# The overflow branch ahead of the last combine, and an end in four pieces

**Trace summary.** How to read it: one execution, slowest core, us unless ns; L and a number is a source line. 1 busy time by engine, 2 the same in 40 slices (tenths; PEclk the granted TensorE clock), 3 DMA queues, 4 the chain that set the end, 5 groups by cost and what they waited for, 6 DMA issues and landing times.

```text
span 1329.8 us, 18106 instructions
## 1 busy us (share of the span) xinstructions
PE 1206.0 (91%) x6766; PEld 591.5 (44%) x6766; DVE 391.4 (29%) x1027; ACT 192.6 (14%) x362; POOL 20.2 (2%) x32
## 2 busy tenths in 40 slices
PE   5999999999699999998888999898888989998885
PEld 5888777688633333332233333332332333333221
DVE  2605799612422113211111322111111222211112
ACT  1222233200211102111001101100011110011001
POOL 0001010100000000000000000000000000000000
PEclk9999999899779999999999999999999999999998
DMA  9944321265259999999999999999999999999994
GB/s 283 278 149 121 101 95 64 87 266 202 83 207 413 417 418 418 418 418 418 418 417 417 417 419 418 418 418 418 418 417 417 416 417 419 418 418 417 416 417 186
DMA packets 113352, 445.20 MB, mean 335 GB/s; under 512 B 9731, under 2 KB 46947, under 8 KB 80515
## 3 DMA queue, kind: packets, MB, share of 16 engines
q1 hardware_dynamic: 109408, 441.48, 83.2%
q10 hardware_dynamic: 3907, 3.21, 0.8%
HBM read 443.61 MB, written 1.05 MB: 334 GB/s over the span
## 4 chain that ended last, share of the span: by engine, by line
PE 36%; DMA 29%; SPq 21%; DVE 8%; issue 3%; ACT 2%; ACTq 1%; DVEq 0%; POOL 0%; POOLq 0%
DMA ring<-in_w_mlp_dram 29%; SPq L325 21%; PE bank L624 15%; PE bank L430 10%; PE bank L433 5%; DVE over L1110 2%; PE bank L619 1%; PE bank L606 1%; DVE arena L1085 1%; DVE arena L1081 1%; PE bank L693 1%; PE bank L658 1%; PE bank L413 0%; DVE arena L1069 0%; ACT arena L842 0%
## 5 line engine op out<-in xcount | busy, mean ns | idle before, releaser
L624 PE MATMUL bank<-ring,arena 128*64 128x512 f32 x3072 | 704.4, 601 | 63.4 <-DMA ring<-in_w_mlp_dram 63.4
L624 PEld LDWEIGHTS bank<-ring,arena 128*64 128x64 f32 x3072 | 203.0, 137 | 516.8 <-issue 325.2
L1233 DVE TENSOR_TENSOR arena<-bank,b1T 128x256 f32<-128x256 f32 x128 | 53.8, 420 | 625.7 <-PE bank L658 623.3
L430 PE MATMUL bank<-hT,ring 128*128 128x256 f32 x576 | 130.0, 387 | 0.8 <-DVE hT L986 0.8
L430 PEld LDWEIGHTS bank<-hT,ring 128*128 128x128 f32 x576 | 112.2, 195 | 17.2 <-DVE hT L986 1.2
L433 PE MATMUL bank<-ring,hT 128*128 128x256 f32 x320 | 72.1, 386 | 2.2 <-DVE hT L1145 2.2
L901 ACT ACTIVATE arena<-bank 128x512 f32<-128x512 f32 x32 | 19.1, 597 | 362.2 <-PE bank L624 362.1
L433 PEld LDWEIGHTS bank<-ring,hT 128*128 128x128 f32 x320 | 61.5, 194 | 11.1 <-DVE hT L1145 2.6
L619 PE MATMUL bank<-arena 64*128 64x512 f32 x264 | 65.6, 615 | 0.8 <-ACT arena L911 0.8
L606 PEld LDWEIGHTS bank<-slotP,hb 128*128 128x128 bf16 x1536 | 47.7, 99 | 27.1 <-issue 23.5
L606 PE MATMUL bank<-slotP,hb 128*128 128x64 bf16 x1536 | 51.5, 195 | 3.1 <-DVE arena L1217 3.1
(11 more groups left out here) (199 smaller groups left out, 692.6 us busy)
## 6 DMA issues: line engine op xcount, KB each, us to landing
ring<-in_w_mlp_dram SPq DMA_DIRECT2D x384, 1024.0 KB, 22.1
ring<-in_w_in_dram SPq DMA_DIRECT2D x24, 1024.0 KB, 10.1
ring<-in_w_br_attn_dram SPq DMA_DIRECT2D x4, 1024.0 KB, 4.9
ring<-in_w_br_ssm_dram SPq DMA_DIRECT2D x4, 1024.0 KB, 4.9
ring<-in_w_out_dram SPq DMA_DIRECT2D x4, 1024.0 KB, 4.9
xres<-in_x_dram ACTq DMA_DIRECT2D x1, 1024.0 KB, 4.9
out_dram<-hN SPq DMA_DIRECT2D x2, 512.0 KB, 2.7
cst<-shape_constants_dram ACTq DMA_DIRECT2D x1, 736.0 KB, 6.6
```

The costliest lines, as they stand in the source:

```text
L430: last = nc.tensor.matmul(o, w[:, k, a * P:(a + 1) * P], rhs[:, k, :], start=(k == 0), stop=(k == KD - 1))
L624: return nc.tensor.matmul(bank[b][side * CAP:(side + 1) * CAP, :], tokens, w, start=start, stop=stop, skip_group_check=True)
L1233: step(V.tensor_tensor(o.rearrange("p (m s) -> p m s", m=4), bank[b][:, half].rearrange("p (m s) -> p m s", m=4), bias[:, m0:m0 + 4].unsqu ...
```

**Timings so far.**

| | us |
|---|---|
| median of 3 runs | 1324.25 (1319.51 to 1324.43) |
| the profiled execution, its own time | 1331.59 |
| its span in the profile | 1329.8 |
| PE / DVE / ACT / POOL busy in it | 1206.0 / 391.4 / 192.6 / 20.2 |

**Task.**

```python
for l in range(DEPTH):
    x = x + token_mixer(rmsnorm(x, g_mix[l]), ...)
    x = x + moe_ffn(rmsnorm(x, g_ffn[l]), ...)   # top-4 of 32 experts, weighted sum
return rmsnorm(x, g_final)

def rmsnorm(x, g):
    y = x * lax.rsqrt(jnp.mean(x * x, axis=-1, keepdims=True) + NORM_EPS)
    return y * g
```

**Change tried.** The branch now stands ahead of the last four combines on TensorE. In it, each pass runs the common `combine` of the pass before into the accumulating banks 4 to 7, and its own products use banks 0 to 3, so that the branch has no adds of its own. The flag is loaded ahead of the expert loop on TensorE, ScalarE and VectorE. The last combines signal `c_even` and `c_odd` one by one. Adds, squares, scalings and stores each work on quarters of 128 x 512; GpSimd makes the reciprocal root for each token tile by itself. The copy of one element after the branch is gone. The mean's factor 1/1024 goes into the squares (scale 1/32).

```diff
@@ SyncE
-            sp.wait_ge(fin_ready, 1)
-            sp.dma_start(out[0, 0:P, :], hN[:, 0, :]).then_inc(out_done, 16)
-            sp.wait_ge(fin_ready, 2)
-            sp.dma_start(out[0, P:SEQ, :], hN[:, 1, :]).then_inc(out_done, 16)
-            sp.wait_ge(out_done, 32)
+            for q in range(4):
+                t, half = q // 2, slice((q % 2) * 512, (q % 2 + 1) * 512)
+                sp.wait_ge(fin_ready, q + 1)
+                sp.dma_start(out[0, t * P:(t + 1) * P, half], hN[:, t, half]).then_inc(out_done, 16)
+            sp.wait_ge(out_done, 64)
@@ TensorE
+            pe.wait_ge(route_ready, 1)
+            again = pe.value_load(over_i[0:1, 0:1], min_val=0, max_val=1)
             with pe.Fori(0, NE // BODY - 1) as i:
...
-            pe.wait_ge(ys_ready, 1 + NE)
             pe.wait_ge(pw_ready, NE + 1)
-            for q in range(4):
-                combine(q, stop=True).then_inc(c_psum, 1)
-            pe.wait_ge(route_ready, 1)
-            again = pe.value_load(over_i[0:1, 0:1], min_val=0, max_val=1)
             with pe.If(again > 0):
-                pe.wait_ge(c_added, 4)
...
                     for r in range(NPASS - 1):
                         n = e * (NPASS - 1) + (r + 1)
+                        pe.wait_ge(ys_ready, NE + n)
+                        for q in range(4):
+                            last = combine(q)
+                            if q == 2:
+                                last.then_inc(over_even, 1)
+                        last.then_inc(over_odd, 1)
                         pe.wait_ge(over_place, n)
-                        gather(0, 6)
-                        slot_transposes(0, 7).then_inc(over_x, 1)
+                        gather(0, 3)
+                        slot_transposes(0, 2).then_inc(over_x, 1)
...
-                        pe.wait_ge(over_ys, n)
-                        for q in range(4):
-                            last = combine(q, b0=0, start=True, stop=True)
...
+                pe.wait_ge(ys_ready, 1 + NE + NE * (NPASS - 1))
+            pe.wait_ge(ys_ready, 1 + NE)
+            for q in range(4):
+                combine(q, stop=True).then_inc(c_odd if q % 2 else c_even, 1)
@@ ScalarE
+            act.wait_ge(route_ready, 1)
+            again = act.value_load(over_i[0:1, 0:1], min_val=0, max_val=1)
             with act.Fori(0, NE // BODY) as i:
...
-            act.wait_ge(sum_done, 1)
-            for t in range(TT):
-                nc.scalar.activation(hN[:, t, :], xres[:, t, :], ACT.Square, accum_out=stat[:, 30 + t:31 + t]).then_inc(fsq_ready, 1)
+            for q in range(4):
+                act.wait_ge(sum_ready, q + 1)
+                half = slice((q % 2) * 512, (q % 2 + 1) * 512)
+                nc.scalar.activation(hN[:, q // 2, half], xres[:, q // 2, half], ACT.Square, scale=1.0 / 32,
+                                     accum_out=stat[:, 30 + q:31 + q]).then_inc(fsq_ready, 1)
@@ GpSimd
-            pool.wait_ge(fsq_ready, 2)
-            rsqrt_mean(30, TT, D).then_inc(fr_ready, 1)
+            for t in range(TT):
+                pool.wait_ge(fsq_ready, 2 * t + 2)
+                a, b = stat[:, 30 + 2 * t:31 + 2 * t], stat[:, 31 + 2 * t:32 + 2 * t]
+                link(nc.gpsimd.tensor_scalar(a, a, b, EPS, ALU.add, ALU.add))
+                nc.gpsimd.tensor_tensor(a, a, stat[:, 40:41], ALU.pow).then_inc(fr_ready, 1)
@@ VectorE
+            dve.wait_ge(route_ready, 1)
+            again = dve.value_load(over_i[0:1, 0:1], min_val=0, max_val=1)
             with dve.Fori(0, NE // BODY - 1) as i:
...
-            dve.wait_ge(c_psum, 4)
-            add_sums(c_added, SUMS)
-            dve.wait_ge(c_added, 4)
...
-            dve.wait_ge(route_ready, 1)
-            again = dve.value_load(over_i[0:1, 0:1], min_val=0, max_val=1)
             with dve.If(again > 0):
...
-            V.tensor_copy(cnt[:, 0:1], cnt[:, 0:1]).then_inc(sum_done, 1)
-            dve.wait_ge(fr_ready, 1)
+            for q in range(4):
+                dve.wait_ge(c_odd if q % 2 else c_even, q // 2 + 1)
+                x_ = xres[:, q // 2, (q % 2) * 512:(q % 2 + 1) * 512]
+                V.tensor_tensor(x_, x_, bank[SUMS + q][:, :], ALU.add).then_inc(sum_ready, 1)
             dve.wait_ge(gfin_in, 16)
-            for t in range(TT):
-                V.scalar_tensor_tensor(hN[:, t, :], xres[:, t, :], stat[:, 30 + t:31 + t], gfin, ALU.mult, ALU.mult).then_inc(fin_ready, 1)
+            for q in range(4):
+                t, half = q // 2, slice((q % 2) * 512, (q % 2 + 1) * 512)
+                dve.wait_ge(fr_ready, t + 1)
+                V.scalar_tensor_tensor(hN[:, t, half], xres[:, t, half], stat[:, 30 + 2 * t:31 + 2 * t], gfin[:, half],
+                                       ALU.mult, ALU.mult).then_inc(fin_ready, 1)
```

More of the change, by code:

```diff
@@ L235, in encoder_layer @@
         pw_psum = sem("pw_psum"); pw_ready = sem("pw_ready")
-        hb_ready = sem("hb_ready"); res_ready = sem("res_ready"); ys_ready = sem("ys_ready"); c_psum = sem("c_psum"); c_added = sem("c_added")
+        hb_ready = sem("hb_ready"); res_ready = sem("res_ready"); ys_ready = sem("ys_ready"); c_even = sem("c_even"); c_odd = sem("c_odd")
         over_full = sem("over_full"); over_place = sem("over_place"); over_x = sem("over_x"); over_xr = sem("over_xr")
         over_h = sem("over_h"); over_ga = sem("over_ga"); over_sg = sem("over_sg"); over_act = sem("over_act")
-        over_y = sem("over_y"); over_ys = sem("over_ys"); over_c = sem("over_c"); over_added = sem("over_added")
+        over_y = sem("over_y"); over_odd = sem("over_odd")
         over_step = sem("over_step"); over_left = sem("over_left"); over_even = sem("over_even")
-        fsq_ready = sem("fsq_ready"); fr_ready = sem("fr_ready"); fin_ready = sem("fin_ready"); sum_done = sem("sum_done")
+        fsq_ready = sem("fsq_ready"); fr_ready = sem("fr_ready"); fin_ready = sem("fin_ready"); sum_ready = sem("sum_ready")
         def mix_slot(n):
@@ L700, in _ @@
                 expert(NE // BODY - 1, c, c == BODY - 1)
-            pe.wait_ge(ys_ready, 1 + NE)
             pe.wait_ge(pw_ready, NE + 1)
-            for q in range(4):
-                combine(q, stop=True).then_inc(c_psum, 1)
-            pe.wait_ge(route_ready, 1)
-            again = pe.value_load(over_i[0:1, 0:1], min_val=0, max_val=1)
             with pe.If(again > 0):
-                pe.wait_ge(c_added, 4)
-                nc.tensor.transpose(bank[7][:, 0:P], ident, ident).then_inc(over_left, 1)
-                nc.tensor.transpose(bank[7][:, 0:P], ident, ident).then_inc(over_y, 1)
+                pe.wait_ge(ys_ready, 1 + NE)
+                nc.tensor.transpose(bank[2][:, 0:P], ident, ident).then_inc(over_left, 1)
+                nc.tensor.transpose(bank[2][:, 0:P], ident, ident).then_inc(over_y, 1)
                 with pe.Fori(0, NE) as e:
@@ L723, in _ @@
                                 o = spot(m % KD) * CAP
-                                last = nc.tensor.matmul(bank[4 + m // 8][:, o:o + CAP],
+                                last = nc.tensor.matmul(bank[m // 8][:, o:o + CAP],
                                                         ring[:, k, m * P:(m + 1) * P], x32[:, k, :],
@@ L733, in _ @@
                                 o = (k % 2) * D + side * 512
-                                last = half_product(0, side, act32[:, spot(k), :], ring[:, k // 2, o:o + 512],
+                                last = half_product(2, side, act32[:, spot(k), :], ring[:, k // 2, o:o + 512],
                                                     k == 0, k == KD - 1)
@@ L738, in _ @@
                         last.then_inc(over_y, 1)
-                        pe.wait_ge(over_ys, n)
-                        for q in range(4):
-                            last = combine(q, b0=0, start=True, stop=True)
-                            if q == 2:
-                                last.then_inc(over_even, 1)
-                        last.then_inc(over_c, 1)
+                pe.wait_ge(ys_ready, 1 + NE + NE * (NPASS - 1))
+            pe.wait_ge(ys_ready, 1 + NE)
+            for q in range(4):
+                combine(q, stop=True).then_inc(c_odd if q % 2 else c_even, 1)
         @block.scalar
@@ L915, in _ @@
                     expert(i, c)
-            act.wait_ge(route_ready, 1)
-            again = act.value_load(over_i[0:1, 0:1], min_val=0, max_val=1)
             with act.If(again > 0):
@@ L923, in _ @@
                         n = e * (NPASS - 1) + (r + 1)
+                        act.wait_ge(over_even, n)
+                        act.wait_ge(over_odd, n)
                         act.wait_ge(over_x, n)
-                        nc.scalar.activation(slotWT, bank[7][:, 0:256], ACT.Copy)
+                        nc.scalar.activation(slotWT, bank[2][:, 0:256], ACT.Copy)
                         act.wait_ge(over_ga, n)
@@ L929, in _ @@
                         act.wait_ge(over_y, n + 1)
-                        nc.scalar.activation(ysb, bank[0][:, :], ACT.Copy).then_inc(over_ys, 1)
```

(18 more changed lines are left out.)

**After the run.** New time over old: 0.9962, so close to no change.

The changed kernel took 1322.08 us (median of 20 runs) against 1328.45 us for the kernel before (20 runs, the three of the first table among them, 1319.51 to 1331.49). The ratio of the ordinary runs is 0.9962, with a 95% interval of 0.9944 to 0.9981: about 5.0 us (0.0038 x 1328.45) off, and 2.5 to 7.4 us by the interval. Two of the 20 runs of the changed kernel took 3105 and 4471 us and are left out of the ratio; the other 18 lie between 1315.75 and 1327.34 us, with a median of 1320.39. What made the two long isn't shown.

A forecast was written before the change was run, and what follows sets the result against it. Weight transfers were taken to bound the kernel up to the last expert, then a serial end. Adds 1.0, gap 1.74, squares 1.3, scalings 1.2 and store 0.6, less 0.2, gave 5.7 us off: 1318.5 us, range 1314.5 to 1321.5.

The forecast's parts named there:

- a serial end 5.7 us shorter: From the last expert's combines to the span's end: all savings less about 0.2 us given back, 5.7 us or 0.43%.
- the level: Time of the kernel before, from which the saving was subtracted: 1324.25 us, the median of three runs.
- The adds start earlier: Last expert's adds: starting once combines 0 and 1 end, near 1315.6, they run to 1318.1, 1.0 us earlier.
- the skip is hidden: Flag and branch after the adds: skip taken while an engine waits anyhow, so 1.74 us between adds and squares are gone.
- the way to a slower kernel: Ahead of the last combines: TensorE's skip costs several us and the loop fetches worse, about 1328 us; slower got 0.05.
- GpSimd keeps its 1.09 us: Between the last square's accumulator read and the scaling: GpSimd's step stays at 1.09 us, saving nothing.
- The pieces of scaling and store: At the end: two half scalings of 0.62 us replace 2.48 us, 1.2 us off; last 256 KB lands 0.6 us sooner.
- the second store of 512 KB queue behind the first: Final stores of the kernel before: both land after 2.7 us, the second queued behind the first.
- unnamed losses: Four stores, 2 KB packets, more semaphores and TensorE's skip over a long branch: perhaps 0.2 us given back.
- waiting for weight transfers up to the last expert: Everything up to the last expert: the kernel waits for its weight transfers, and the change touches nothing there.

**Why the prediction was right and where it missed.**

The prediction gave 1318.5 us in a range of 1314.5 to 1321.5, from a serial end 5.7 us shorter, and thought a change within half a per cent the likeliest, which it was. Measured were 1322.08 us, 0.6 us above the range, a ratio of 0.9962 (0.9944 to 0.9981), and a tail (from the start of the last expert's output copy to the end of the span) 5.08 us shorter. The mechanism held; the level that it was subtracted from did not, and this step alone put the time outside the range. One term of the saving was mis-sized besides.

**The cause of the outcome.** The serial end, from the last expert's output copy to the end of the span, shrank from 15.88 to 10.80 us, and the expert loop stayed at 881.82 us in both traces. With the new order alone (the flag loaded ahead of the loop, the branch ahead of the last combines, each add on its own combine, no empty copy) and the end unsplit, it was 13.27 us; with the pieces alone, the branch still between adds and squares, 15.21 us. So the order brings 2.61 us and the pieces by themselves 0.67. The remaining 1.80 us need both: squares of quarters can run beside the adds only once no branch stands between them, and 1.78 of the 1.80 us lie in the step from the last add to the last square's read.

**The adds start earlier and the skip is hidden: right.** The prediction put the first add 1.0 us earlier, and it came 0.90 earlier. It let 1.74 us of flag, branch and empty copy vanish and the last square stay with 0.85 us; from the last add to the last read it is now 0.81 us, against 3.93. TensorE's jump over a long branch, which was the way to a slower kernel, is not seen: the combines start 0.65 us after the output copy, before as after (0.70 with the order alone). In the kernel before with VectorE's flag load alone moved ahead of the loop, the tail was 14.98 us, so the load was 0.90 us of the 1.74.

**"GpSimd keeps its 1.09 us": wrong, it was 1.81.** This is the term that failed in the sum. By splitting the end, the change itself set the first tile's scalings beside GpSimd's work for the second tile. There GpSimd's two small operations took 0.75 and 0.85 us. With the first tile's scalings held back, so that VectorE was idle, the same two took 0.30 and 0.57, and the step 1.18 us. A sign of this stood in the trace of the kernel before: GpSimd's addition of 128x256 takes 1.22 or 1.23 us the seven times that VectorE works beside it, and 0.72 us (at 255.31) the one time that VectorE is idle. VectorE's scaling reads two tensors from SBUF, `xres` and `gfin`. The last add, which reads one from SBUF and one from PSUM, ran beside GpSimd's first operation for the first tile, and that took 0.30 us, no more than beside an idle VectorE. The Trainium skill, SBUF — State Buffer, section "Who interferes with whom", says that a VectorE instruction with two SBUF inputs contends with a GpSimd instruction that reads SBUF, one with at most one such input and no 2-port mode does not, and the later of two that contend waits for the first to finish. By that rule both readings agree: GpSimd's first operation of the second tile starts at 1309.29 us, 0.16 us after the scaling, and ends at 1310.04, after the first half scaling (0.75 us from 1309.13, so to 1309.88) is done. That the loss comes from VectorE's running scalings is shown (the stores that start behind them were held back too, but the slow first operation began 0.62 us ahead of the first store); that it is the shared port, and no other resource of the two, is the page's rule and wasn't isolated by a run.

**The pieces of scaling and store: nearly right.** A half scaling in a row starts 0.66 us after the one before it and lasts 0.75, not 0.62, so this step saved 1.07 us, not 1.2. The last store gave 0.71 us instead of 0.6. The prediction had the second store of 512 KB queue behind the first; the trace doesn't show this, as both landed 2.7 us after their own issue, though the second was issued 1.19 us behind the first. With 0.2 us allowed for unnamed losses the sum was 5.7; the terms as measured are 0.90 + 3.12 - 0.72 + 1.07 + 0.71 = 5.08.

**The level: wrong, and the step that failed.** The prediction subtracted from 1324.25 us, the median of three runs, and allowed 3.0 us above its forecast. Over 20 runs the kernel before has a median of 1328.45, 4.2 us more. With the measured saving of 5.08 us, 1324.25 would still have given 1319.2, inside the range. Nor is 1328.45 a fixed level: 19 later runs of the same kernel, taken beside the experiments, have a median of 1325.04 (1320.22 to 1331.36). And without its two runs of over 3000 us the changed kernel has a median of 1320.39, inside the range too. So how far a median lands from the forecast is in part luck. The forecast ratio, 1318.5 / 1324.25 = 0.9957, is inside the measured interval, and 0.9957 x 1328.45 would have been 1322.7. A sign was there: the profiled execution of before took 1331.59 us, 7 us above that median. The prediction also read the kernel as waiting for weight transfers up to the last expert. That holds for the expert loop, not for what stands ahead of it: there the chain goes through TensorE and VectorE, and there the spread lies, in a few short stretches. The chain of waits of the kernel before, then of the changed one (start us, us, what), ahead of the loop:

```profile
250.29 1.97 PE bank L547 x4
252.26 2.02 PE bank L557 x4
...
254.74 8.12 PE bank L430 x32
...
314.32 29.59 PE bank L433 x128
...
353.61 5.19 PE bank L586 x32
...
370.20 7.12 PE bank L693 x8
377.32 16.77 PE bank L624 x64
```

```profile
249.75 1.08 PE bank L547 x4
250.83 1.07 PE bank L557 x4
...
252.36 7.17 PE bank L430 x32
...
310.99 27.91 PE bank L433 x128
...
348.83 4.82 PE bank L586 x32
...
365.05 3.81 PE bank L693 x8
368.86 15.40 PE bank L624 x64
```

The same matmuls take 9.5 us longer in the first (0.89 + 0.95 + 0.95 + 1.68 + 0.37 + 3.31 + 1.37), of the 9.82 us by which the two differ up to the second expert's copy. TensorE's time there by stretch, in the kernel before and then in the changed one (stretch, its length, PE busy, granted clock as a share of full speed, DMA share, GB/s):

```profile
250.00:260.00 10.00, 9.24 (x28) 0.67 0.07 23
...
340.00:350.00 10.00, 4.49 (x22) 0.94 0.38 146
...
370.00:380.00 10.00, 10.00 (x20) 0.50 0.00 1
```

```profile
250.00:260.00 10.00, 9.53 (x45) 1.00 0.05 14
...
370.00:380.00 10.00, 10.00 (x44) 0.91 0.65 256
```

In the kernel before, TensorE is busy for 4.49 of the 10 us from 340 to 350, ahead of the routing, and from 370 to 380 us the granted clock is 0.50, that is 1.2 in place of 2.4 GHz. How long it stays there differs between executions: in the kernel before, the matmuls of the experts' biases at line 693 ran at half clock (7.12 us), in the changed one's profile nearly all at full (3.81). They are the same instructions in both, and the edit doesn't decide it: of the other four traces three have 7.12 us there, that of the changed kernel's order alone among them, and one, the kernel before with its flag loaded early, has 3.75. The Trainium skill, TensorE: Matmul & The Clock Gate, section "What's actually happening", names just these two levels for the array's clock, and the trace agrees: where the granted clock is 0.50, these matmuls take 1.87 times as long (7.12 / 3.81). In the 18 runs of the changed kernel that the ratio compares, those with a mean granted clock of 0.985 or more took 1315.75 to 1320.46 us, and those with 0.982 took 1323.70 to 1327.34. All six traces cut at the same marks, in us: from the start to ScalarE's second copy at line 903 (the second expert's), from there to the last of them, and the tail (10.9 us between these two are the same in all):

| kernel | mean clock | to the second expert's copy | loop | tail | span |
|---|---|---|---|---|---|
| before | 0.980 | 421.21 | 881.82 | 15.88 | 1329.8 |
| changed | 0.988 | 411.39 | 881.82 | 10.80 | 1314.9 |
| changed, end unsplit (order alone) | 0.984 | 412.48 | 881.75 | 13.27 | 1318.4 |
| before, end in pieces (pieces alone) | 0.984 | 414.75 | 881.74 | 15.21 | 1322.6 |
| changed, first tile's scalings held back | 0.982 | 418.41 | 881.55 | 11.54 | 1322.4 |
| before, VectorE's flag loaded early | 0.986 | 410.48 | 881.75 | 14.98 | 1318.1 |

The stretch up to the second expert's copy varies by 10.7 us in no order that follows the edits (the kernel before has the longest, and the same with only its flag loaded early the shortest), the loop by 0.3 us. What decides in one execution when the clock returns stays open; no run here was made to settle it.

**What to carry to other kernels.**

Work that a serial end needs only for a rare case (a flag, a branch) belongs where its engine waits anyhow, and its first gain is that it lets the steps on either side overlap: splitting the end brought 0.67 us with the branch in the way and 2.47 us without it. When an end is split so that two engines overlap, ask which operands each reads: with GpSimd's pair beside VectorE operations with two SBUF inputs the step was 0.63 us longer than beside an idle VectorE. And where executions spread by more than the change is worth, cut the traces at marks that both have and compare the stretch that was changed; don't subtract a forecast saving from the median of three runs.

**What the runs showed of the hardware.**

- GpSimd's operations on 128x1 took 0.30 and 0.57 us with VectorE idle and 0.75 and 0.85 us beside scalings of 128x512 with two SBUF inputs. Its addition of 128x256 took 1.22 or 1.23 us with VectorE at work all along and 0.72 us with VectorE idle.
- VectorE's load of a flag into a register cost 0.90 us. A taken branch over a body that isn't run cost 0.06 us and 0.53 us more until the next instruction of VectorE; on TensorE, placed where it waits for the output copy, it cost nothing in one trace and 0.05 us in another.
- Two stores of 512 KB landed 2.7 us after their issue, four of 256 KB 2.0 to 2.1 us after theirs; from the issue of the last to the end of the span it was 3.16 and 2.45 us.
- One and the same kernel spreads by 11.6 us (1315.75 to 1327.34, 0.9%); six traces place 10.7 us of such differences ahead of the second expert's copy, and in the two that were compared most of it is TensorE's, whose granted clock falls to 0.50 and comes back at different times.
